# Either of two PSUM bank pairs for the latents and queries of every token group, in a hybrid decoder layer

## What was changed

Groups 1 to 7 get the same candidates for the latents and queries as group 0 has: the pair that begins at bank 6 or the pair that begins at bank 4, where they had only the pair 6 and 7. Nothing else in the program text differs; the order of the instructions is worked out anew from it.

```diff
     def qkv(g):
         gi, sl = g % GPS, g % 2
         kb = MB + g * 100 - 160 if g else LB + 250
-        sq, lat_banks = g // GPS, (6, 4) if g == 0 else (6,)
+        sq, lat_banks = g // GPS, (6, 4) if g == 0 else (6, 4)
         sc.key = kb - 10
         for tt in range(TPG):
...
             qs, q2 = sc.slot(lat_banks, 2, "q"), sc.slot(lat_banks, 2, "q")
             k_, v_ = sc.slot(DB, 1, "q"), sc.slot(DB, 1, "q")
```

## The computation

```python
x = x + 0.5 * swiglu(rmsnorm(x, ffn1_norm), ...)        # 1024 -> 2816 -> 1024
h = rmsnorm(x, mix_norm)
proj = h @ w_in          # q_lat 384 | kv_lat 256 | k_rope 32 | xc, gB, gC 1024 each | gate logits 2048
q = (rmsnorm(q_lat, q_a_norm) @ w_uq).reshape(b, s, 8, 96)
c_kv = rmsnorm(kv_lat, kv_a_norm)
k_nope = (c_kv @ w_uk).reshape(b, s, 8, 64)
v = (c_kv @ w_uv).reshape(b, s, 8, 64)
k = concatenate([k_nope, k_rope of all heads], -1)
q, k = rmsnorm(q, q_head_norm), rmsnorm(k, k_head_norm)  # then rotary on the last 32 columns
y_a = causal_block_attention(q, k, v) @ w_proj_attn
y_b = (gB * conv3(gC * xc)) @ w_proj_conv                # causal, depthwise, width 3
merged = sigmoid(gates A) * y_a + sigmoid(gates B) * y_b
x = x + merged @ w_out
x = x + 0.5 * swiglu(rmsnorm(x, ffn2_norm), ...)
```

## Where the time went without the edit

| | |
|---|---|
| time, median of 3 runs | 3018.95 us (3017.91 to 3022.24) |
| time of the profiled execution | 3022.92 us |
| its span, slowest core | 3021.4 us (cores from 3011.8 to 3021.4 us) |
| TensorE (PE) matmuls busy | 2987.0 us, 99% |
| VectorE (DVE), ScalarE (ACT), GpSimd (POOL) busy | 33%, 33%, 25% |
| chain that ended last | PE 97%, DMA 1% |
| granted TensorE clock, all cores | 0.999 to 1.000 of full speed |

### Profiler output for the unedited kernel

How to read it: one execution, slowest core, us unless ns; L and a number is a source line. 1 busy time by engine, 2 the same in 40 slices (tenths; PEclk the granted TensorE clock), 3 DMA queues, 4 the chain that set the end, 5 groups by cost and what they waited for, 6 DMA issues and landing times.

```text
span 3021.4 us, 47199 instructions; the slowest of 8 cores (3011.8 to 3021.4 us)
## 1 busy us (share of the span) xinstructions
PE 2987.0 (99%) x16000; PEld 1415.6 (47%) x16000; DVE 982.6 (33%) x1477; ACT 1011.2 (33%) x1798; POOL 749.0 (25%) x1415
## 2 busy tenths in 40 slices
PE   7999999999999999999999999999999999999999
PEld 3444444444444454545444445454444444444444
DVE  4223133223234544443554626242211121211111
ACT  2112112112124566768536476772210110110110
POOL 2101011111044654443645636221100000000000
PEclk9999999999999999999999999999999999999999
DMA  9967867998728786856796959587783674232212
GB/s 180 162 163 174 178 181 159 166 189 208 152 66 192 152 187 160 182 155 158 171 210 151 224 134 203 145 185 206 130 149 112 147 181 118 77 105 98 77 50 91
DMA packets 365400, 462.95 MB, mean 153 GB/s; under 512 B 218096, under 2 KB 227568, under 8 KB 363760
## 3 DMA queue, kind: packets, MB, share of 16 engines
q1 hardware_dynamic: 327152, 315.94, 41.6%
q0 software_dynamic: 31680, 120.93, 22.5%
q10 hardware_dynamic: 6336, 23.07, 1.9%
HBM read 394.63 MB, written 107.81 MB: 166 GB/s over the span
## 4 chain that ended last, share of the span: by engine, by line
PE 97%; DMA 1%; issue 0%; ACT 0%; SPq 0%; DVE 0%; POOL 0%; ACTq 0%; DVEq 0%; POOLq 0%
PE pb L1066 40%; PE pb L1315 23%; PE pb L1093 20%; PE pb L1277 4%; PE pb L1384 3%; PE pb L1173 2%; PE pb L1290 2%; PE pb L1212 1%; PE pb L1216 1%; DMA rng<-w 0%; DMA h<-hq 0%; DMA xr<-x 0%; ACT pt L1281 0%; PE pb L1013 0%; POOL mg L1362 0%
## 5 line engine op out<-in xcount | busy, mean ns | idle before, releaser
L1066 PE MATMUL pb<-hT,gu 128*128 128x512 bf16 x5632 | 1220.1, 380 | 1.6 <-DVE hT L1015 1.6
L1066 PEld LDWEIGHTS pb<-hT,gu 128*128 128x128 bf16 x5632 | 551.5, 98 | 667.4 <-issue 5.3
L1070 ACT ACTIVATE sg<-pb 128x512 f32<-128x512 f32 x352 | 210.1, 597 | 1206.4 <-PE pb L1066 1201.6
L1093 PE MATMUL pb<-wd,actT 128*128 128x512 bf16 x2816 | 610.2, 379 | 0.0
L1315 PE MATMUL pb<-hM,rng 128*128 128x512 bf16 x2560 | 601.0, 379 | 2.5 <-DMA rng<-w 1.2
L1072 DVE TENSOR_TENSOR actT<-sg,pb 128x512 bf16<-128x512 f32 x352 | 242.1, 688 | 933.5 <-PE pb L1066 927.6
L1281 ACT ACTIVATE pt<-pb,negM,rK 128x512 bf16<-128x512 f32 (+3 forms) x640 | 421.9, 712 | 67.0 <-PE pb L1277 52.4
L1093 PEld LDWEIGHTS pb<-wd,actT 128*128 128x128 bf16 x2816 | 275.6, 98 | 331.4
L1315 PEld LDWEIGHTS pb<-hM,rng 128*128 128x128 bf16 x2560 | 246.6, 98 | 274.3 <-issue 4.5
L1053 POOL DMA_DIRECT2D gu<-w x88 | 47.2, 536 | 662.7 <-PE pb L1066 574.0
L1097 DVE SCALAR_TENSOR_TENSOR xr<-pb,xr 128x512 f32<-128x512 f32 x128 | 88.4, 691 | 374.2 <-PE pb L1093 369.4
(11 more groups left out here) (111 smaller groups left out, 1801.3 us busy)
## 6 DMA issues: line engine op xcount, KB each, us to landing
rng<-w SPq DMA_DIRECT2D x448, 256.0 KB, 4.3
gu<-ws POOLq DMA_DIRECT2D x88, 512.0 KB, 8.0
gu<-w POOLq DMA_DIRECT2D x88, 512.0 KB, 4.6
xr<-x SPq DMA_DIRECT2D x67, 512.0 KB, 5.6
w<-gu ACTq DMA_DIRECT2D x44, 512.0 KB, 5.4
w<-ws POOLq DMA_DIRECT2D x32, 522.0 KB, 22.6
x<-xr SPq DMA_DIRECT2D x32, 512.0 KB, 5.7
xm<-x SPq DMA_DIRECT2D x64, 256.0 KB, 6.1
```

Of the source, the lines that this page charges most:

```text
L1066: op("pe", [lambda e, k=k, a=a, b=b, i=i, sl=sl: e.matmul(bank(b), lhsT=gu[i][:, a, k, :], rhs=hT[sl][:, k, :], start=(k == 0), stop=(k == ...
L1070: op("act", lambda e, q=q, bg=bg: e.activation(out=sg[q][:], in_=bank(bg), func=AF.Silu), c_act(512), bg.deps, [d_sg[q]])
L1093: op("pe", [lambda e, k=k, b=b, hf=hf, j=j, u=u: e.matmul(bank(b), lhsT=actT[:, j, k, u * 128:(u + 1) * 128], rhs=wd[:, k, hf * 512:(hf + ...
```

## Expected

The prediction took TensorE to bound the kernel in the mixer. It summed -3 us for the wait and +3 us for banks and waits, with some 6 us of scatter, to 3019 us, range 3010 to 3031.

## Timing with the edit

Run time stayed within half a per cent, down by 0.16%.

The changed kernel takes 3016.8 us (median of 20 runs) and the kernel before 3021.09 us (median of 20 runs, in turn with it). The ratio is 0.9984, with a 95% interval from 0.9978 to 0.9991: about 4.8 us (0.0016 * 3021), and not nothing. The ratio leaves out the executions in which the cores of one die ran at a lower granted clock, five of the changed kernel's 20; the one profiled here is the slowest of the other 15.

A forecast was written before the change was run, and what follows sets the result against it.

The forecast's parts named there:

- That TensorE bounds the mixer: In the mixer, TensorE is busy 1040.0 of 1050 us, against 508 to 610 us on the other engines.
- That 10.0 us of idle time is all that could be won: TensorE's idle time in the mixer, 10.0 us, is the most any edit to this stage could win back.
- That the pair of banks is awaited for about 3 us, which a second pair removes: Latent matmuls waited 3.1 us on VectorE and 0.3 us on ScalarE reading queries; a second pair removes about 3 us at most.
- That sharing the scores' banks would cost 1 to 4 us, put at 3: Banks 4 and 5 also serve scores and attention outputs; fewer banks lengthen score waits: 1 to 4 us, +3 in the sum.
- That the new order scatters by some 6 us with no direction: Order worked out anew; TensorE's pace varies with the matmul mixture, without any visible wait: scatter of some 6 us either way.
- The likeliest of the three cases: For the whole run, time within 0.2% of before: chance 0.56, against 0.18 faster and 0.26 slower.

## Afterwards

### Why the prediction was wrong: right engine, right size of the wait, wrong place of the gain

The main cause, outright: the change made the kernel 0.16% faster because the program's planner, given other candidate banks, worked out another order of all instructions, and this order leaves TensorE about 2.5 us less idle in the mixer (8.7 in place of 11.2 us of waits, mean of eight cores in one execution of each kernel; the mixer as a whole is 3.1 us shorter, and the rest of the 4.8 us is not taken apart). A second pair without a new order brought nothing that can be measured, and a new order without a second pair brought as much. Three more runs bear it out. With the old order kept and the second pair used where it fits, the ratio to the kernel before was 1.0005 (0.9995 to 1.0016). With one pair as before, but an order from 8 passes of the planner in place of 4, it was 0.9987 (0.9977 to 0.9997). With both pairs, but the order that 3 passes of the planner give, it was 1.0008 (0.9998 to 1.0018). The changed kernel has 0.9984 (0.9978 to 0.9991).

- **That TensorE bounds the mixer** held: a matmul of the projections still costs 0.234 us, and the gain is idle time of this engine. **That 10.0 us of idle time is all that could be won** was read from a stretch that ends at 1900 us, while the mixer runs to 2100, and on a core with a wait of 3.1 us that most cores did not have. On a core without that wait the idle time up to 1900 us went only from 7.3 to 7.1 us, and from there to 2085 us, where the forecast did not look, from 2.7 to 0.2.
- **That the pair of banks is awaited for about 3 us, which a second pair removes**, was right in size on the cores that the two pages show (3.1 us before, 0.7 after) and wrong as a cause. Only two of the eight cores had such a long wait before (3.1 and 3.8 us). On the mean of the eight cores the wait went from 1.1 to 0.7 us, so this term was worth 0.4 us and not 3. With one pair and the order from 8 passes, no core had a wait of the latents in the profiled execution.
- **That sharing the scores' banks would cost 1 to 4 us, put at 3**, came in part, and at another place. The scores' own wait for the exponentials, which was to grow, was 2.4 us on the mean of the cores before and 2.5 after. But the queries now wait 1.1 us on every core until ScalarE has read scores out of their banks, which no core did before. Whether the other new waits (of the output projections behind ScalarE, 0.9 us) belong to the banks or to the order is not shown. As a sum the term failed: TensorE's waits other than those of the latents fell from 10.1 to 8.0 us.
- **That the new order scatters by some 6 us with no direction** is the step that failed most. The forecast gave the order a width, for which it showed no working, and a mean of zero, so it named 3019 us, no change. The runs show that this term was the outcome: orders of the same work, the changed kernel's among them, spread from 0.9984 to 1.0008, that is 0.0024 * 3021 = 7 us. The forecast's reason for the scatter, matmuls that cost more or less by their mixture without any visible wait, was not what moved the time: on a core with no long wait 2.6 of 2.9 us were visible waits. That the width came out about right is luck in part. The direction could not be read from the trace, but the planner had a figure for it, which the forecast did not use: it planned 3018.5 us for the order of the changed kernel and 3019.8 us for the one before. That is the right direction at a quarter of the size. The planned spans of the two other orders, 3015.8 us (one pair, 8 passes) and 3025.5 us (both pairs, 3 passes), went the same way as the measured ratios (0.9987, and 1.0008, which is not clear of 1), though the two fast kernels, 3 us apart in the plan, measured alike.
- **Where the idle time went** was not foreseen. On a core with no long wait in either profile the mixer fell from 1241.7 to 1238.8 us: idle time rose by 0.4 us up to 1480 us of the run, fell by 1.8 us up to 2035 us, and by 1.2 us in the last 50 us, where TensorE waited for streamed weights. These last waits stood on five of eight cores before, up to 3.4 us, and on one after, 0.2 us. Gone on all eight cores is also 1.8 us that the scores waited for VectorE (1.0) and ScalarE (0.8) to read other tiles out of their banks; with the old order kept and the second pair used, these 1.8 us are there again on the mean of the cores, so they belong to the old order.
- **The time lay in the range**: 3016.8 us in 3010 to 3031. The likeliest of the three cases, within 0.2%, came too, but by its edge: a gain of 0.16%, with an interval to 0.22%, is clear of zero, and the forecast named none.

The Trainium skill says in "Perfetto Trace Analysis", section Matmul Optimizations, that all 8 PSUM banks should be in use for the most parallelism between instructions. The kernel before follows this already: its scores and attention outputs go through banks 0 to 5, its latents and queries through 6 and 7. The rule does not say how the eight are best dealt, and here another dealing in the old order brought no gain (1.0005).

What stays open: the old order could take the second pair at only half of the places tried, so a gain of the banks at the remaining hand-overs, 3.1 and 3.8 us on two cores, isn't excluded by that run alone. The run with one pair and no such wait makes the pair unnecessary for a gain of this size all the same. No run puts the changed kernel's own order on one pair, so whether that order would keep its gain without the second pair is not shown.

### What to carry to other kernels

Where a program plans its own order from assumed costs, any edit to the planner's input draws a new order, and the edit's own effect is then mixed with that draw. Before you credit a small gain to the resource that you added, run the resource in the old order and a new order without the resource; here a larger number of planning passes alone gave 0.9987. If the planner works out a span, compare it before and after the edit: here both orders that it planned shorter ran faster and the one that it planned longer did not, though three orders are few and the sizes did not fit. And read a wait on all cores before you price it: the 3.1 us on the core of the page were no wait at all on five of the eight.

### What the runs showed of the hardware that was not expected

A wait can cost more than its length: in the three places shown here the granted clock of TensorE fell at its end or right behind it. Core 0 of the kernel before, around its wait of 3.1 us for the pair:

```profile
1556.00:1561.00 5.00, 1.90 (x11) 1.00 1.45 313
1561.00:1575.00 14.00, 14.00 (x65) 0.88 0.95 240
```

and core 7 of the same run, which did not wait:

```profile
1556.00:1561.00 5.00, 5.00 (x31) 1.00 1.05 244
1561.00:1575.00 14.00, 14.00 (x74) 1.00 1.07 254
```

Core 0 idled 3.1 us and then got a mean clock of 0.88 for 14 us, so part of that stretch was at the lower of its two levels (1.2 of 2.4 GHz; from 1562 to 1564 us the granted clock was 0.50): 14 * 0.12 = 1.7 us more. In the changed kernel core 3 was hit twice near the end of the mixer, by these two waits (1975 to 2100 us):

```profile
PE pb L1315 <- POOL mg L1362: 3.7, 1, 3.7
PE pb L1277 <- ACT pt L1281: 2.0, 1, 2.0
```

The granted clock in the stretches at and behind them:

```profile
1985.00:1990.00 5.00, 4.07 (x19) 0.66 0.99 298
...
2047.00:2052.00 5.00, 2.59 (x7) 0.61 1.01 290
2052.00:2055.00 3.00, 3.00 (x9) 0.52 1.05 235
```

These 13 us lose 5 * 0.34 + 5 * 0.39 + 3 * 0.48 = 5.1 us at the most, beside 5.7 us of waits; together they are about the 10.1 us by which its mixer (1248.9 us) is longer than that of core 7 (1238.8 us). The time of the program is that of its slowest core, so a wait that strikes one core of eight in a run is paid in full. In its profiled execution the kernel with one pair and the order from 8 passes had no wait above 1.4 us between 855 and 2120 us on any core, and its cores end within 3.0 us of each other (3007.5 to 3010.5 us), against 9.6 us in the kernel before and 11.2 us in the changed one. That is the luck of one execution and no merit of the order: over all executions that its ratio rests on, its cores end 7.0 us apart in the median, those of the kernel before 6.6 and those of the changed kernel 5.1.
